# RWKV chunk recurrence: how 80 triangular blocks reach their partitions, and how they are inverted

**Profiler page.** How to read it: one execution, slowest core, us unless ns; L and a number is a source line. 1 busy time by engine, 2 the same in 40 slices (tenths; PEclk the granted TensorE clock), 3 DMA queues, 4 the chain that set the end, 5 groups by cost and what they waited for, 6 DMA issues and landing times. The chain is left out here.

```text
span 2209.6 us, 55198 instructions
## 1 busy us (share of the span) xinstructions
PE 1965.7 (89%) x24331; PEld 1357.2 (61%) x24331; DVE 579.8 (26%) x1485; ACT 398.7 (18%) x1105; POOL 72.6 (3%) x131
## 2 busy tenths in 40 slices
PE   6898788687789999899897699999999999999975
PEld 3566566566467777656566676666766656666533
DVE  2002655554310000132156434111121111111103
ACT  2001543333110000101223212111111111010102
POOL 0000011010000000000000000000000000000001
PEclk9999999999899999999998669999999999999987
DMA  7973799999524140394412037699999888879894
GB/s 263 337 265 102 201 365 400 298 350 342 199 108 153 57 168 23 97 304 160 121 39 72 13 103 294 248 384 341 371 375 376 331 326 321 339 265 410 312 407 167
DMA packets 261146, 541.54 MB, mean 245 GB/s; under 512 B 27445, under 2 KB 70386, under 8 KB 260908
## 3 DMA queue, kind: packets, MB, share of 16 engines
q1 hardware_dynamic: 246086, 490.20, 62.0%
q0 software_dynamic: 13088, 45.49, 5.7%
q10 hardware_dynamic: 1734, 2.32, 0.4%
HBM read 523.22 MB, written 14.75 MB: 243 GB/s over the span
## 5 line engine op out<-in xcount | busy, mean ns | idle before, releaser
L2619 PE MATMUL PS<-moe_ring,moe_X 128*32 128x256 f32 (+1 forms) x5760 | 316.6, 367 | 24.7 <-DMA moe_ring<-in_moe_w 18.4
L2619 PEld LDWEIGHTS PS<-moe_ring,moe_X 128*32 128x32 f32 x5760 | 191.7, 111 | 134.0 <-issue 23.8
L2639 PE MATMUL PS<-moe_ring,moe_HT 128*32 128x256 f32 x4224 | 264.6, 380 | 2.9 <-DVE moe_Y L2892 1.7
L1079 PE MATMUL PS<-H,ffn_ring 128*128 128x320 f32 x704 | 191.5, 435 | 3.5 <-ACT H L238 3.5
L2619 PE MATMUL PS<-moe_ring,H 128*32 128x256 f32 (+1 forms) x3456 | 187.0, 364 | 8.1 <-issue 4.5
L2639 PEld LDWEIGHTS PS<-moe_ring,moe_HT 128*32 128x32 f32 x4224 | 144.9, 110 | 67.2 <-issue 5.7
L1079 PEld LDWEIGHTS PS<-H,ffn_ring 128*128 128x128 f32 x704 | 134.8, 192 | 60.0 <-issue 4.7
L2774 ACT ACTIVATE moe_silu<-PS 128x128 f32<-128x128 f32 (+1 forms) x144 | 38.6, 268 | 667.9 <-PE PS L2619 667.9
L2619 PEld LDWEIGHTS PS<-moe_ring,H 128*32 128x32 f32 x3456 | 115.4, 111 | 69.0 <-issue 7.4
L422 PE MATMUL PS<-H,w_ring 128*128 128x320 f32 x512 | 147.5, 447 | 11.0 <-DMA w_ring<-in_w_in_even 5.8
L780 PE MATMUL PS<-ident,KV 128*128 128x128 f32 x832 | 117.2, 296 | 42.5 <-DMA KV<-in_cache_win_kv 29.9
(11 more groups left out here) (493 smaller groups left out, 1991.0 us busy)
## 6 DMA issues: line engine op xcount, KB each, us to landing
moe_ring<-in_moe_w SPq DMA_DIRECT2D x168, 1024.0 KB, 9.9
moe_ring<-in_moe_w SPq DMA_DIRECT2D x40, 2048.0 KB, 15.0
ada_ring<-in_ada_w SPq DMA_DIRECT2D x24, 2048.0 KB, 13.5
KV<-in_cache_win_kv SPq DMA_DIRECT2D x80, 512.0 KB, 16.6
KV<-in_cache_moba_kv SPq DMA_DIRECT2D x64, 512.0 KB, 14.6
KV<-in_cache_moba_kv POOLq DMA_DIRECT2D x64, 512.0 KB, 10.6
ffn_ring<-in_ffn_w SPq DMA_DIRECT2D x14, 2048.0 KB, 12.8
moe_ring<-in_moe_w SPq DMA_DIRECT2D x32, 512.0 KB, 6.9
```

Of the source, the lines that this page charges most:

```text
L1079: mm = pe.matmul(PS[:, 2 * (f % 2) + w, 0:TOK], RING[:, (n + w) % R, k, m * P:(m + 1) * P], rhs[:, k, :], start=(k == 0), stop=(k == KT - 1))
L2619: mm = pe.matmul(PS[32 * j:32 * j + 32, i % 2, 0:2 * w].rearrange("p (a n) -> p a n", a=2), X[:, k, UNIT * u:UNIT * (u + 1)], RING[:, slot ...
L2639: mm = pe.matmul(PS[32 * g:32 * g + 32, 3, 0:256], HT[:, i % 2, 32 * j:32 * j + 32], rows[:, 256 * g:256 * (g + 1)], start=(j == 0), stop= ...
```

**Starting point.**

| what | value |
|---|---|
| time, median of 3 (lowest to highest) | 2218.67 us (2206.73 to 2226.88) |
| the profiled execution: time, span | 2211.11 us, 2209.6 us |
| mean granted TensorE clock | 0.934 |
| busy share of the span: PE, PEld, DVE, ACT, POOL | 89%, 61%, 26%, 18%, 3% |
| this phase in the span | about 1175 to 1310 us |
| its solve on VectorE | 31 multiplies, 31 reductions, 1195.9 to 1236.2 us |

**Computes.**

```python
def rwkv7_scan(r, w, k, v, kk, a, s0):
    def step(s, inp):
        r_t, w_t, k_t, v_t, kk_t, a_t = inp
        sa = jnp.einsum('bhvk,bhk->bhv', s, -kk_t)
        s = (s * w_t[:, :, None, :] + sa[..., None] * (kk_t * a_t)[:, :, None, :]
             + v_t[..., None] * k_t[:, :, None, :])
        return s, jnp.einsum('bhvk,bhk->bhv', s, r_t)

    s, y = lax.scan(step, s0, tuple(t.swapaxes(0, 1) for t in (r, w, k, v, kk, a)))
    return y.swapaxes(0, 1), s
...
# 8 heads of 64; one prompt of 256 tokens, and 8 samples of 8 tokens each; float32
```

**Modification.** The 80 blocks now reach their partitions by 32 matmuls against the identity (one for each column t: 32 partitions x 80 in, 80 x 32 out), in two PSUM banks that ScalarE copies to UB. They are placed ahead of the second pair of key products. The way through DRAM back to UU is kept. The inversion starts from W = I and, for j from 31 to 1, adds to all rows above j the outer product of column j of U and row j of W; before, it formed row s as a sum of inner products. The later waits on the counter of DMA transfers count two transfers instead of four.

```diff
--- before.py
+++ after.py
@@ -1736,7 +1736,9 @@
         SN = SO
         GE, BKN, VV = sb("GE", [64, NCH, NH, 64]), sb("BKN", [64, NCH, 512]), sb("VV", [64, NCH, 512])
         ARS = sb("ARS", [P, 4, NB, CH])
-        scratch_u, scratch_w = (nc.dram_tensor(n, (NQ, CH, CH), F32).ap() for n in ("scratch_u", "scratch_w"))
+        scratch_w = nc.dram_tensor("scratch_w", (NQ, CH, CH), F32).ap()
+        u_turned, ub_set = sem("x_u_turned"), sem("x_ub_set")
+        PER_BANK = 512 // CH
         (masks_in, states_in, m_done, m_out, moved, solved, chain_sem, g_done, g_out, sn_turned, st_set, st_zero, bkn_done, bkn_out, vv_done, vv_out,
          r0_done, r0_out, ars_zero, ars_set, sb2_done, sb2_out) = (sem("x_" + n) for n in (
              "masks_in", "states_in", "m_done", "m_out", "moved", "solved", "chain", "g_done", "g_out", "sn_turned", "st_set", "st_zero",
@@ -1761,13 +1763,9 @@
                 for b in range(NB):
                     sp.dma_start(SN[:, b], io["state_rwkv"][b].rearrange("(i g) v k -> (g v) i k", g=2)).then_inc(states_in, 16)
                 ahead.load_retention_half(sp)
-                sp.wait_ge(m_out, 6)
-                sp.dma_start(scratch_u.rearrange("q s t -> s q t"), UU[:]).then_inc(moved, 16)
-                sp.wait_ge(moved, 16)
-                sp.dma_start(UB, scratch_u).then_inc(moved, 16)
                 sp.wait_ge(solved, 1)
                 sp.dma_start(scratch_w, WB_).then_inc(moved, 16)
-                sp.wait_ge(moved, 48)
+                sp.wait_ge(moved, 16)
                 sp.dma_start(UU[:], scratch_w.rearrange("q s t -> s q t")).then_inc(moved, 16)
                 sp.wait_ge(so_out, 4)
                 sp.dma_start(io["rwkv_sample"].rearrange("b (i g) v k -> (g v) b i k", g=2), SO[:]).then_inc(stored, 16)
@@ -1795,6 +1793,10 @@
                 for pair in range(NCH // 2):
                     if pair == 1:
                         pe.wait_ge(m_out, 6)
+                        for t in range(CH):
+                            at = t % PER_BANK * CH
+                            mm = pe.matmul(PS[0:NQ, t // PER_BANK, at:at + CH], UU[:, :, t], ident[0:CH, 0:CH], start=True, stop=True)
+                        mm.then_inc(u_turned, 1)
                     if pair >= 2:
                         pe.wait_ge(g_out, 2 * (pair - 1))
                     for c in range(2 * pair, 2 * pair + 2):
@@ -1805,6 +1807,7 @@
                     mm.then_inc(g_done, 1)
 
                 pe.wait_ge(states_in, 16 * NB)
+                pe.wait_ge(ub_set, CH // PER_BANK)
                 for b in range(NB):
                     for h in range(NH):
                         at = (b % 2) * 256 + h // 2 * HD
@@ -1942,7 +1945,7 @@
                         mm = pe.matmul(PS[lo(h), 4, h // 2 * CH:(h // 2 + 1) * CH], ST[lo(h), 0, h // 2, :], AR[lo(h), h // 2, s, 1, :], start=True, stop=True)
                     mm.then_inc(y1_done, 1)
                     if s == 0:
-                        pe.wait_ge(moved, 64)
+                        pe.wait_ge(moved, 32)
                     pe.wait_ge(rh_set, 2 * (s + 1))
                     solve(s, 2).then_inc(c_done, 1)
                     samples_first(s)
@@ -1966,6 +1969,10 @@
 
             @block.scalar
             def _(act):
+                act.wait_ge(u_turned, 1)
+                for a in range(CH // PER_BANK):
+                    act.activation(UB[:, :, PER_BANK * a:PER_BANK * (a + 1)].rearrange("q s t -> q t s"),
+                                   PS[0:NQ, a, :].rearrange("q (t s) -> q t s", s=CH), ACT.Copy).then_inc(ub_set, 1)
                 act.wait_ge(sn_turned, 1)
                 for n in range(4):
                     act.activation(ST[:, 1 + 2 * n:3 + 2 * n], PS[:, n, :].rearrange("p (b i k) -> p b i k", b=2, i=4), ACT.Copy).then_inc(st_set, 1)
@@ -1991,7 +1998,7 @@
                             act.activation(VV[0:CH, NPC + p, :], PS[0:CH, 6 + p, :], ACT.Copy).then_inc(su_set, 1)
                     if s == 1 or s == 2:
                         if s == 1:
-                            act.wait_ge(moved, 64)
+                            act.wait_ge(moved, 32)
                         for b in range(4 * (s - 1), 4 * s):
                             act.activation(BKM[:, b, :], BKN[:, NPC + b // EACH, :], ACT.Copy, scale=ROWS[:, b:b + 1]).then_inc(bkm_set, 1)
                     if s == 2:
@@ -2024,14 +2031,14 @@
                                           GM[:, kinds(2 * pair), :].unsqueeze(1).unsqueeze(1).broadcast_to([64, 2, 4, 64]), ALU.mult).then_inc(g_out, 1)
 
                 chain.link(dve.memset(SCR[0:NQ, 1, 0:CH * CH:CH + 1], 1.0))
-                dve.wait_ge(moved, 32)
-                for s in range(CH - 2, -1, -1):
-                    n = CH - 1 - s
-                    tmp = TB[:, 0:n * n].rearrange("q (t j) -> q t j", j=n)
-                    chain.link(dve.tensor_tensor(tmp, WB_[:, s + 1:CH, s + 1:CH].rearrange("q j t -> q t j"),
-                                                 UB[:, s, s + 1:CH].unsqueeze(1).broadcast_to([NQ, n, n]), ALU.mult))
-                    last = dve.tensor_reduce(WB_[:, s, s + 1:CH], tmp, AX.X, ALU.add)
-                    if s:
+                dve.wait_ge(ub_set, CH // PER_BANK)
+                for j in range(CH - 1, 0, -1):
+                    n = CH - j
+                    tmp = TB[:, 0:j * n].rearrange("q (s t) -> q s t", t=n)
+                    chain.link(dve.tensor_tensor(tmp, UB[:, 0:j, j:j + 1].broadcast_to([NQ, j, n]),
+                                                 WB_[:, j:j + 1, j:CH].broadcast_to([NQ, j, n]), ALU.mult))
+                    last = dve.tensor_tensor(WB_[:, 0:j, j:CH], WB_[:, 0:j, j:CH], tmp, ALU.add)
+                    if j > 1:
                         chain.link(last)
                 last.then_inc(solved, 1)
```

**After the run.** About level: a run takes 0.44% less time than it did.

The changed kernel takes 2206.47 us (median of 20 runs, 2196.66 to 2218.32) against 2218.38 us before; the ratio is 0.9956, with a 95% interval of 0.9941 to 0.9972, so it is 6 to 13 us faster. The profiled execution took 2205.22 us, its span 2203.7 us, mean granted clock 0.939.

What follows compares the result with a forecast made beforehand. The prediction took VectorE to bound the kernel where the change acts. An earlier recurrence (14 us) plus TensorE's clock (7 us) gave a 21 us gain: 2197 us predicted, range 2176 to 2211.

Steps and rivals of the forecast that it cites:

- The inversion: VectorE's solve of the triangular blocks: 62 linked operations on 10,912 instead of 20,832 elements, 23.5 us instead of 40.2.
- Another chain ends last: Before the recurrence: key work about 3 us later, then VectorE's six additions, end last; recurrence starts 14 us earlier, not 22.
- The step that failed: Inside the pair products: 32 small TensorE products and two ScalarE copies were estimated to add 2 to 3.5 us.
- The start of the inversion: On VectorE: masking moves back by about 3 us, so the solve starts near 1190 instead of 1195.9 us.
- The clock: TensorE in the recurrence: idle gap nearly goes, one or two passes run at full clock, 3.6 us each, 7 us.
- The strongest rival: Strided multiplies and copies cost several times the estimate; solve over 50 us, kernel about 2226 us; chance of slower 0.03.

**Why the prediction was wrong: the transposing matmuls put the key work back by 10 us instead of 3, and the clock fell earlier.**

**The measured gain.** The kernel became about 10 us faster (ratio 0.9956) because the inversion on VectorE fell from 40.2 to 23.1 us, and it did not become 17.5 us faster because the 32 transposing matmuls, 8.96 us of TensorE, stand ahead of nearly all key work (the products that need no W, the inverse of the blocks), which then ended last. The recurrence over the prompt's eight chunks starts with the first product with W and needs both. The key work ended 57.7 us into the phase instead of 47.7. The other 1 us of this is in the key products right behind the new matmuls: they began at clock 0.50 and took 5.6 us instead of 4.6. With the new inversion alone, the blocks still going through DRAM, the key work ended at 47.7, the first product with W started 52.4 us into the phase instead of 60.1, and the kernel took 2202.43 us (ratio 0.9921). With the new way alone and the old inversion the kernel took 2219.78 us (ratio 0.9992). The forecast was a gain of 21 us; the measured gain is about half of it, although the time lies inside the wide range of 2176 to 2211 us that was given.

**The inversion: right.** It was priced at 23.5 us, by a fixed time for each operation and 1.07 ns for each element, and took 23.1. Its multiply and its addition of 256 elements took 420 and 422 ns, where the addition that the price was taken from took 424. The old multiply, over a view with its inner two axes exchanged, took 1782 ns for 961 elements, well above that price.

**Another chain ends last: right in kind, wrong in size.** The prediction had the key work end later than the return of W through DRAM, and six additions of VectorE behind it. The additions did end the wait in front of the first product. But the key work was put 3 us later and came 10.0 us later, so the recurrence started 7.4 us earlier and not 14.

**The step that failed: 2 to 3.5 us for the matmuls and the copies.** The prediction priced the 32 matmuls and the two copies together at 2 to 3.5 us and named no row for it. The matmuls alone took 8.96 us, the two copies 1.91 us. The 32 float32 matmuls are 64 records, 137 ns apart; the estimate leaves at most 55 ns for each. These matmuls stream 32 columns against 80 weight columns, 32x32 and 32*80 in the timeline, and the load of the weights sets the pitch: their loads were in progress for 8.82 of the 8.96 us, and when only the distance between the weight columns was changed and the data streamed stayed the same, the pitch at full clock fell from 137 to between 68 and 72 ns. The Trainium skill, TensorE: Matmul & The Clock Gate, LDWEIGHTS (loading the stationary operand), says that a load's time goes by its columns and not by its rows, and gives columns over 1.2 in ns; for 80 columns that is an estimate of 67 ns a load. With consecutive columns at full clock the runs showed 68 to 72 ns, so there the trace agrees; at half clock it was 133 ns, and with columns 128 bytes apart 137 ns at either clock. On the latter the Trainium skill, SBUF — State Buffer, Door 1: The DMA port swizzle, says that an access which crosses to a new 16-byte line of SBUF pays a penalty. That fits the 72 against 137 ns at full clock, but no run here tried other distances. Two causes thus cover each other here: consecutive columns alone left 8.65 us, with the clock at 0.50, and only with matmuls added in front of them as well, whose results nobody reads, did the 64 records take 5.65 us.

**The start of the inversion: wrong for the same reason.** It was expected some 15 us into the phase; it came at 22.0, later than before (20.8), so the trip through DRAM that was taken away gained nothing. The blocks were ready at 16.7 us. But VectorE first had to mask the key products, which come behind the new matmuls on TensorE: this masking was put about 3 us later and ended 10.1 us later (21.9 against 11.9 us into the phase). This cost no time by itself, as W was back before the key work was done.

**The clock: the direction right, the size wrong.** The forecast gave the recurrence one or two passes at full clock, 7 us in all. A pass is one of the eight chunks. The idle time in front of it did shrink, from 18.7 to 1.2 us, and the clock was at 1.00 at its start. It fell 1.8 us into the first pass, which took 7.1 us instead of 8.8; the later ones took 9.0 to 9.1 us as before, until the clock came back. Over the phase that is 9.4 us gained, 7.4 of them ahead of the recurrence and 1.9 in it, against a forecast of 14 and 7. With matmuls added in front of the first pass and inside the first three, whose results nobody reads, all but the last 0.3 us of the first pass ran at full clock and it took 5.5 us, so the 3.6 us that were set for one pass are about right (8.8 less 5.5 is 3.3). Yet the clock fell at its end, and the kernel took 2213.13 us. Here the removal of one idle stretch did not keep the clock through the passes behind it; why it fell there stays open.

**The strongest rival** was an inversion and copies slowed by strides, which would have made the kernel slower than before. The additions and multiplies showed no such cost. The ScalarE copies, which write with gaps, took 1061 ns for 512 elements, and the inversion started 5.3 us after them, so they did not set its start.

**What to carry to other kernels.**

Price a transposing matmul with many weight columns and little data by the load of its weights: by their columns, by how they lie in memory, and at the clock that the stage really has. When a detour through DRAM runs beside other work, moving it onto an engine that is on the path can take back what it gives. Look also at what each engine's program has ahead of the work that you set free. Test each half of a change alone: here one half alone was worth 17.5 us, the other alone nothing, and both together 10. Whether the new matmuls would cost less at another place in TensorE's program was not tried. And if an idle stretch goes, don't count on the full clock for the work behind it without a run that shows how long it holds.

**What the runs showed of the hardware that was not expected.**

- The loading of 80 float32 weight columns from 32 partitions: 68 to 72 ns a record when consecutive at clock 1.00, 133 ns at 0.50; 137 ns when 128 bytes apart, at either clock.
- The clock fell from 1.00 to 0.50 although TensorE had no gaps in its records: with consecutive weight columns and matmuls added in front, after 3.6 us of the transposing matmuls. In the changed kernel's recurrence it stayed at 0.50 for some 50 us with records without a gap (busy 8.00 of 8.00 us from 1242 to 1250 and from 1284 to 1292), and returned near 1293.
- A ScalarE copy of 512 float32 elements from PSUM took 1061 ns when it wrote 128 bytes apart, over 80 partitions; others in the same phase, which write consecutively over 32 to 128 partitions, took 586 to 603 ns.
- When the clock came back varied by one pass from one profiled execution to another, which is worth 3.3 us in comparing two profiles.
